# GpSimd instead of VectorE for four weight splits beside the attention's output projection

**Profiler page.** The page is one execution under the profiler, slowest core; times in us unless marked ns, Lnnn a source line. Parts: engine busy times, 40 slices in busy tenths (PEclk is TensorE's granted clock), DMA queues, the critical chain, the costliest instruction groups (busy, mean ns, idle before and its releaser), DMA issues.

```text
span 1386.4 us, 21292 instructions
## 1 busy us (share of the span) xinstructions
PE 1321.3 (95%) x7893; PEld 1117.7 (81%) x7893; DVE 895.3 (65%) x1706; ACT 648.1 (47%) x1023; POOL 331.6 (24%) x227
## 2 busy tenths in 40 slices
PE   5999999999998999999999989999999988899997
PEld 3678888888765888888888757888888877899997
DVE  4667776677687644323456779777777957665573
ACT  4435445444356433223333365455555645654554
POOL 1000000000202654105541031111111301780961
PEclk9999999999999999999999999999999999999999
DMA  9644333325461632334324424533333365456643
GB/s 346 182 129 130 122 125 124 126 86 195 152 213 31 182 92 75 91 106 121 91 68 139 120 91 122 154 93 94 95 95 95 122 209 156 130 159 182 200 133 107
DMA packets 274787, 183.16 MB, mean 132 GB/s; under 512 B 6642, under 2 KB 249106, under 8 KB 274706
## 3 DMA queue, kind: packets, MB, share of 16 engines
q1 hardware_dynamic: 274162, 180.00, 43.1%
q10 hardware_dynamic: 544, 2.10, 0.4%
HBM read 181.03 MB, written 1.05 MB: 131 GB/s over the span
## 4 chain that ended last, share of the span: by engine, by line
PE 80%; DVE 11%; ACT 4%; issue 2%; SPq 1%; DMA 1%; POOL 1%; DVEq 0%; ACTq 0%
PE bank L2136 20%; PE bank L2138 20%; PE bank L2137 20%; DVE wl L1342 3%; PE bank L2151 2%; PE bank L2152 1%; PE bank L2153 1%; PE bank L2202 1%; ACT wh L821 1%; DVE conv L1801 1%; PE bank L2722 1%; PE bank L2251 1%; PE bank L2709 1%; PE bank L2708 1%; PE bank L2710 1%
## 5 line engine op out<-in xcount | busy, mean ns | idle before, releaser
L2136 PE MATMUL bank<-hh,wh 128*128 128x512 f32 (+1 forms) x1298 | 461.0, 355 | 10.7 <-DVE wl L1342 5.1
L2138 PE MATMUL bank<-hh,wl 128*128 128x512 f32 (+1 forms) x1298 | 456.3, 352 | 0.0
L2137 PE MATMUL bank<-hl,wh 128*128 128x512 f32 (+1 forms) x1298 | 455.9, 351 | 0.0
L821 ACT ACTIVATE wh<-wraw 128x1024 fp32r<-128x1024 f32 (+2 forms) x265 | 256.5, 985 | 107.3 <-PE bank L2138 96.3
L1342 DVE TENSOR_TENSOR wl<-wraw,wh 128x1024 fp32r<-128x1024 f32 (+2 forms) x187 | 205.8, 1123 | 134.1 <-ACT wh L821 134.0
L2136 PEld LDWEIGHTS bank<-hh,wh 128*128 128x128 f32 x1298 | 247.4, 191 | 45.4 <-DVE wl L1342 7.5
L2138 PEld LDWEIGHTS bank<-hh,wl 128*128 128x128 f32 x1298 | 247.3, 191 | 32.7
L2137 PEld LDWEIGHTS bank<-hl,wh 128*128 128x128 f32 x1298 | 247.6, 191 | 30.4
L1801 DVE SCALAR_TENSOR_TENSOR conv<-bank,pv,conv 128x189 f32<-128x189 f32 (+3 forms) x396 | 173.2, 437 | 131.4 <-ACT conv L1094 103.3
L712 POOL TENSOR_TENSOR wl<-wraw,wh 128x1024 fp32r<-128x1024 f32 x78 | 187.2, 2412 | 172.9 <-ACT wh L821 172.4
L2136 PE MATMUL bank<-fh,wh 128*128 128x512 f32 (+1 forms) x352 | 119.3, 339 | 2.9 <-POOL fl L732 2.6
(11 more groups left out here) (338 smaller groups left out, 1933.5 us busy)
## 6 DMA issues: line engine op xcount, KB each, us to landing
wraw<-in_ffn_w_up SPq DMA_DIRECT2D x88, 512.0 KB, 3.9
araw<-in_ada_w SPq DMA_DIRECT2D x40, 1024.0 KB, 7.2
wraw<-in_mb_w_in SPq DMA_DIRECT2D x48, 512.0 KB, 4.0
wraw<-in_hg_w_in SPq DMA_DIRECT2D x40, 512.0 KB, 3.8
wraw<-in_ffn_w_down SPq DMA_DIRECT2D x32, 512.0 KB, 3.8
wraw<-in_mb_w_out SPq DMA_DIRECT2D x16, 512.0 KB, 4.9
gates<-in_ada_w SPq DMA_DIRECT2D x5, 1024.0 KB, 9.3
wraw<-in_hg_w_out SPq DMA_DIRECT2D x8, 512.0 KB, 4.9
```

Of the source, the lines that this page charges most:

```text
L821: act.activation(wh[:, n % SLOTS, 0:size], wraw[:, n % SLOTS, 0:size], ACT.Copy).then_inc(w_hi, 1)
L2136: pe.matmul(dst, W, hi(k), start=(k == 0), stop=False, **skip)
L2137: pe.matmul(dst, W, lo(k), start=False, stop=False, **skip)
L2138: ins = pe.matmul(dst, L, hi(k), start=False, stop=(k == nk - 1), **skip)
```

**Timings so far.**

- median of 3 runs: 1386.5 us
- the profiled execution's own time: 1388.17 us
- its span: 1386.4 us
- TensorE busy: 1321.3 us (95%)
- VectorE busy: 895.3 us (65%)
- ScalarE busy: 648.1 us (47%)
- GpSimd busy: 331.6 us (24%)
- VectorE, low parts of weights (`split_lo`): 187 of them, 205.8 us
- GpSimd, low parts of weights (`part`): 78 of them, 187.2 us

**Reference program.**

```python
yx = o @ w_out                                  # the output projection, 1024 x 1024
x = x + mx[2] * rmsnorm(yx, post_norm[l, 0])
hx = modulate(rmsnorm(x, pre_norm[l, 1]), mx[3], mx[4])
a, v = jnp.split(hx @ w_up, 2, axis=-1)         # w_up is 1024 x 5632
yx = (silu(conv(a)) * v) @ w_down
```

**Patch.** The low parts of the first four pieces of layer 0's first feed-forward stage are made by GpSimd, ahead of its `norm_low`, and no longer by VectorE between the products and in `add_and_norm`. In layer 1 VectorE makes them as before.

```diff
@@ plan_ffn_subs
-                        ffp[l, half, "up"][0] + 2 * c + part + 1, "dve" if half == 0 and 2 * c + part < 5 else "pool")
+                        ffp[l, half, "up"][0] + 2 * c + part + 1, "dve" if half == 0 and 4 * (1 - l) <= 2 * c + part < 5 else "pool")
@@ GpSimd
         pool.wait_ge(qin_ready, 2 * HEADS)
         y_low(0, range(2, KT - 1))
+        for part_of in range(4):
+            part(at["up", 0, 0, 0, 0] + part_of)
         norm_low(0, T)
@@ VectorE
-        u0 = at["up", 0, 0, 0, 0]
-        for m, pieces in enumerate(((at["y", 0, 5],), (at["y", 0, 6],), (at["y", 0, 7],), (), (u0,), (u0 + 1,), (u0 + 2,), ())):
+        for m in range(KT):
             plan.wait_emptied(dve, ("y", 0, m))
             products(0, 0, 0, m, T)
-            for w in pieces:
-                split_lo(w)
+            if m < 3:
+                split_lo(at["y", 0, 5 + m])
             if m == 3:
                 ada_add(LATE + 2)
         variance(0, 0, T)
-        add_and_norm(0, 0, T, (u0 + 3,))
+        add_and_norm(0, 0, T, ())
```

**Effect.** The kernel now needs 0.56% more time.

The kernel became slower: 1395.77 us, the median of 5 runs (1393.33 to 1395.99), beside 1386.59 us for the kernel before (1386.39 to 1388.70). The ratio of the means is 1.0056, with a 95% interval of 1.0044 to 1.0067, or 6.1 to 9.3 us: the means differ by 7.76 us and the medians by 9.18, as the runs of either kernel scatter over 2.3 to 2.7 us. The profiled execution took 1395.99 us with a span of 1394.2 us, so 7.8 us more than the profiled execution before.

The account below looks back on a forecast made before the run. VectorE was taken to bound the stretch where the change acts. Delays of 4.2 and 1.7 us made 5.9; 3.4 us of half clock made 9.3, taken as 8.5: 1395.0 us, range 1388.0 to 1398.0.

Parts of the forecast that it names:

- VectorE bounds the stretch: Before the normalization sums, TensorE idles 2.57 us for VectorE's sum of squares; two of four removed splits count, gaining 2.4 us at most.
- Three parts hold VectorE 6.6 us: Beside VectorE's products, each GpSimd part holds VectorE about 2.2 us; less 2.4 gained, the sum comes 4.2 us later.
- GpSimd's reading of two operands as the condition: GpSimd working on two SBUF operands stalled VectorE's two-operand pair about 1.04 of 1.27 us; the products here read two too.
- The fourth part falls on the variance: GpSimd's fourth part meets the variance chain, which also has two-operand operations, for about 1.7 us more.
- TensorE falls to half the clock for the sums: After longer idle time the normalization sums probably run at 1.2 GHz: four pairs at about 0.86 us, 3.4 us more.
- some of it may hide: Of the 9.3 us summed for the whole change, some may hide, so 8.5 us were taken.
- The way to the other side: GpSimd takes its turns without stopping VectorE's products; the sum comes about 2.4 us sooner, time about 1384 us.

**Why the prediction was right in its time, and which of its terms were off.**

The main cause of the slowdown is that GpSimd and VectorE hold each other off when GpSimd reads SBUF and VectorE reads two operands from SBUF, and that GpSimd needs 2.40 us for a split that VectorE makes in 1.22. Each of the three parts that GpSimd made beside VectorE's running sums of products, which TensorE waits for, held these up by about 2.15 us: the first two added 4.30 us to one pair of operations, the third 2.15 us to an addition. In the profiled execution the path from these products to the first feed-forward product grew by 7.92 us: 5.58 are the hold, less the two splits that VectorE was spared ahead of the sums over partitions, and 2.34 are those sums on TensorE at half the clock. With the same parts cut to eight columns, and all waits kept, the kernel took 1383.92 us instead of 1395.77, less than the 1386.91 of the kernel before. The Trainium skill's page "SBUF — State Buffer", section "Who interferes with whom", says that a VectorE instruction with two SBUF inputs contends with a GpSimd instruction that reads SBUF. The traces agree: additions and products of two SBUF tensors were held, by 1.35 to 2.15 us a part, and by 0.48 to 0.84 us beside a copy that GpSimd makes of one tensor; an operation with one operand in a PSUM bank kept its 0.69 us beside the fourth part.

Point by point:

- **VectorE bounds the stretch, and only two of the four splits removed count.** That held. The prediction allowed 2.4 us at most; with GpSimd's work all but gone the first sum started 2.13 us sooner than before the change, counted from the products of the fifth tile, and TensorE's idle time ahead of it fell from 2.57 to 0.41 us, so hardly more was to be had.
- **Three parts hold VectorE 6.6 us, so the sum comes 4.2 us later, and TensorE stands idle for 6.8 us instead of 2.57.** This held: 6.45 us of stretched rows, the sum 4.23 us later, and 6.79 us of idle time.
- **GpSimd's reading of two operands as the condition.** The prediction drew the stall from an instruction of GpSimd that read two SBUF operands. As a condition that is too narrow: with GpSimd's four parts made copies of one operand, the products were held as well, about 0.8 us each by copies of 1.04 us, and the kernel took 1388.17 us. The forecast did not suffer, as the parts do read two.
- **The fourth part falls on the variance, VectorE's steps behind the sums, for 1.7 us.** The mechanism held and the size, for which the prediction gave no sum, was too large: an addition of 0.69 us took 2.04, so 1.35. Part of GpSimd's work ran beside an operation that reads a bank, and was free. With only this split put back on VectorE the way from the first of these steps to the first feed-forward product was as short as before (9.32 us against 9.31), and the kernel took 1392.31 us.
- **TensorE falls to half the clock for the sums, for 3.4 us.** This is the term that was furthest off. The clock did fall, to 0.50 after 6.79 us of idle time, but it rose again 4.4 us after the sums began, and the fourth of the four pairs of sums ran at full clock: 2.34 us instead of 3.4. The prediction had taken the 6.10 us of low clock of another stretch as if they covered all four pairs. With the idle time filled with matrix products of constants the sums took 3.78 us as before the change, and the kernel 1393.04 us.
- **The total.** The terms summed to 9.3 us; 0.8 of them were taken off because "some of it may hide", without a term for what hides, and 8.5 us were forecast. The profiled execution's rows give 7.92, so the sum of the mechanisms was 1.4 us too high, and the deduction brought the forecast nearer by luck. The median's move of 9.18 us lies above the forecast and the difference of the means, 7.76, below it; the interval of 6.1 to 9.3 us does not tell 8.5 from 7.9.
- **The way to the other side**, no stall and 1384 us, was priced well: with the parts cut to eight columns the kernel took 1383.92 us. Its condition, that GpSimd takes its turns without stopping the products, does not hold with full parts.

**What to carry to other kernels.**

Before work goes from VectorE to GpSimd, look at what VectorE will run at that moment: if it reads two SBUF tensors, most of GpSimd's working time is added to it (here 2.15 of 2.40 us), and a split that takes twice as long there is a loss even though GpSimd was idle. Work on GpSimd cost nothing beside a VectorE operation that read a PSUM bank. And a delay that lengthens TensorE's idle time may be paid twice, since here the products behind 6.79 us of idle time began at a granted clock of 0.50, while behind 2.57 us they ran at 1.00.

**What the runs showed of the hardware that was not expected.**

The wait of GpSimd and VectorE for each other is hidden in busy time on both sides. GpSimd's subtraction of eight columns shows as 1.40 us beside VectorE's products and as 0.20 us later; a pair of VectorE's operations beside two full parts shows as 5.17 us instead of 0.87, with no idle time in the row. So VectorE's busy time rose by 3.2 us although it had four splits fewer.

The time at half clock after an idle stretch was not the same everywhere: about 6.1 us at the start of the feed-forward stage before the change, 5.2 us there after it, and 4.4 us at the sums; with the fourth split back on VectorE it was 3.5 us at the sums, behind the same 6.79 us of idle time.
